# Order of the MLA transposes and of the third exponential in the attention steps of a two-layer diffusion backbone

### What is the reference?

```python
def _sdpa(q, k, v, scale):                       # MLA: 4 heads, 96 wide, values 64 wide
    s = jnp.einsum('bqhd,bkhd->bhqk', q, k).astype(F32) * scale
    p = jax.nn.softmax(s, axis=-1).astype(v.dtype)
    return jnp.einsum('bhqk,bkhd->bqhd', p, v)

def _diff_sdpa(q1, q2, k1, k2, v, scale, lam):   # 4 heads, two score maps 64 wide, values 128 wide
    p1 = jax.nn.softmax(jnp.einsum('bqhd,bkhd->bhqk', q1, k1).astype(F32) * scale, axis=-1)
    p2 = jax.nn.softmax(jnp.einsum('bqhd,bkhd->bhqk', q2, k2).astype(F32) * scale, axis=-1)
    return jnp.einsum('bhqk,bkhd->bqhd', (p1 - lam * p2).astype(v.dtype), v)
...
b_lat = _by_query_blocks(lambda q: _sdpa(q, kb_all, vb_all, scale_b), (qb,))
c_lat = _by_query_blocks(lambda a1, a2: _diff_sdpa(a1, a2, k1_all, k2_all, vc_all, scale_c, lam), (q1, q2))
```

### Which lines change?

On TensorE the MLA transposes of step c - 1 come ahead of its diff values. On ScalarE the outputs of the diff values of step c - 1 come behind the third exponential (the MLA scores) of step c, and in even steps behind the copy of the MLA probabilities as well. Waits and work stay the same.

```diff
@@ -1059,8 +1059,8 @@
                     if c < n_steps:
                         scores_mla(c)
                     if c:
+                        transposes_mla(c - 1)
                         values_diff(c - 1)
-                        transposes_mla(c - 1)
                     if c % 2 and c >= 3:
                         values_mla(L, c - 2)
 
@@ -1397,14 +1397,14 @@
                         high_mla(c - 3)
                     if c < n_steps:
                         exponential(c, 1)
-                    if c:
-                        out_diff(c - 1)
                     if c and c % 2 == 0:
                         probabilities_mla(c - 1)
                     if c < n_steps:
                         if c:
                             act.wait_ge(t_mla, st0 + c)
                         exponential(c, 2)
+                    if c:
+                        out_diff(c - 1)
                     if c % 2:
                         if c >= 3:
                             turn_inverse(c - 2)
```

### What did one profiled run look like?

How to read it: one execution, slowest core, us unless ns; L and a number is a source line. 1 busy time by engine, 2 the same in 40 slices (tenths; PEclk the granted TensorE clock), 3 DMA queues, 4 the chain that set the end, 5 groups by cost and what they waited for, 6 DMA issues and landing times.

```text
span 2872.9 us, 43910 instructions
## 1 busy us (share of the span) xinstructions
PE 2814.1 (98%) x16966; PEld 2422.1 (84%) x16966; DVE 1666.0 (58%) x3114; ACT 886.6 (31%) x1378; POOL 106.9 (4%) x82
## 2 busy tenths in 40 slices
PE   6999999999999999999999999999999999999998
PEld 4888888888866788888888888888889867898997
DVE  5876588743557578767777335433434566543443
ACT  4221122232366442211223322122233366422223
POOL 0000000025000000000000000000006000000000
PEclk8999999999999999999999999999999999999999
DMA  6443343423300134433432223221214300333332
GB/s 230 124 132 115 112 124 120 128 58 82 89 17 1 32 115 124 125 117 106 133 121 92 59 66 102 82 66 58 74 56 101 88 22 1 89 89 101 88 96 80
DMA packets 425677, 259.68 MB, mean 90 GB/s; under 512 B 27073, under 2 KB 418857, under 8 KB 425578
## 3 DMA queue, kind: packets, MB, share of 16 engines
q1 hardware_dynamic: 425072, 258.20, 30.3%
q10 hardware_dynamic: 506, 0.13, 0.0%
HBM read 251.88 MB, written 2.10 MB: 88 GB/s over the span
## 4 chain that ended last, share of the span: by engine, by line
PE 94%; DVE 3%; ACT 1%; issue 1%; DMA 1%; SPq 0%; DVEq 0%; ACTq 0%
PE pair L756 57%; PE pair L750 27%; PE pair L1049 2%; PE pair L1002 1%; PE pair L1017 1%; PE pair L1026 1%; PE pair L718 1%; PE pair L1034 1%; PE pair L979 1%; DVE n_lo L1541 0%; DVE mod_acc L1677 0%; DVE lo_w L1502 0%; PE pair L967 0%; PE pair L972 0%; DMA x_tok<-in_ctx 0%
## 5 line engine op out<-in xcount | busy, mean ns | idle before, releaser
L756 PE MATMUL pair<-n_hi,hi_w 128*128 128x260 f32 (+2 forms) x3456 | 847.0, 325 | 12.2 <-DVE n_lo L1541 6.6
L756 PE MATMUL pair<-n_hi,lo_w 128*128 128x258 f32 (+2 forms) x3456 | 842.4, 324 | 0.0
L756 PE MATMUL pair<-n_lo,hi_w 128*128 128x256 f32 (+1 forms) x3456 | 842.0, 324 | 0.0
L756 PEld LDWEIGHTS pair<-n_hi,hi_w 128*128 128x128 f32 x3456 | 531.9, 189 | 74.2 <-DVE lo_w L1502 6.6
L756 PEld LDWEIGHTS pair<-n_hi,lo_w 128*128 128x128 f32 x3456 | 534.3, 189 | 57.2
L756 PEld LDWEIGHTS pair<-n_lo,hi_w 128*128 128x128 f32 x3456 | 533.5, 189 | 56.2
L1502 DVE TENSOR_TENSOR lo_w<-raw_w,hi_w 128x1024 fp32r<-128x1024 f32 (+1 forms) x296 | 394.6, 1333 | 291.7 <-ACT hi_w L1138 290.9
L1138 ACT CAST hi_w<-raw_w 128x1024 fp32r<-128x1024 f32 (+1 forms) x296 | 328.9, 1111 | 661.4 <-PE pair L756 363.3
L1677 DVE SCALAR_TENSOR_TENSOR mod_acc<-mod_w,silu_c,mod_acc 128x256 f32<-128x256 f32 x896 | 364.6, 478 | 0.0
L1600 DVE TENSOR_TENSOR buf<-pair,rstd 128x512 f32<-128x512 f32 (+1 forms) x308 | 164.7, 570 | 305.5 <-PE pair L756 305.5
L750 PE MATMUL pair<-h_hi,hi_w 128*128 128x512 f32 x1232 | 338.9, 345 | 0.0
(11 more groups left out here) (194 smaller groups left out, 1925.0 us busy)
## 6 DMA issues: line engine op xcount, KB each, us to landing
raw_w<-in_ffn_w SPq DMA_DIRECT2D x176, 512.0 KB, 3.8
mod_w<-in_w_mod SPq DMA_DIRECT2D x64, 1024.0 KB, 5.1
raw_w<-in_ffn_w SPq DMA_DIRECT2D x64, 704.0 KB, 4.6
raw_w<-in_w_in SPq DMA_DIRECT2D x38, 512.0 KB, 4.1
raw_w<-in_w_out SPq DMA_DIRECT2D x16, 512.0 KB, 3.8
pro_scale<-in_w_mod SPq DMA_DIRECT2D x2, 2048.0 KB, 15.8
pro_shift<-in_w_mod SPq DMA_DIRECT2D x2, 2048.0 KB, 13.4
x_tok<-in_x SPq DMA_DIRECT2D x4, 512.0 KB, 5.5
```

The source lines that it names most:

```text
L756: mm = pe.matmul(pair[s][:, a:a + m], wt[:, k * P:(k + 1) * P], src[:, of(k):of(k) + m], start=opens, stop=closes)
```

### What were the times without the change?

| | |
|---|---|
| time, median of 3 runs | 2873.28 us (2872.22 to 2878.89) |
| the profiled execution: time / span | 2874.66 us / 2872.9 us |
| mean granted TensorE clock | 0.993 |
| TensorE busy (PE) | 2814.1 us, 98% |
| VectorE busy (DVE) | 1666.0 us, 58% |
| ScalarE busy (ACT) | 886.6 us, 31% |
| chain that ended last | PE 94%, DVE 3%, ACT 1%, issue 1%, DMA 1% |

### What was predicted before the run?

The prediction took TensorE to set the pace in attention steps. Fourteen odd steps losing 0.9 to 1.2 us (12.6 to 16.5), less at most 2.6 in context steps, gave +10 to +16: 2886 us, between 2880 and 2891.

### What happened to the run time?

About level: a run takes 0.35% more time than it did.

| | before | after |
|---|---|---|
| time, median | 2872.94 us (8 runs, 2872.12 to 2878.89) | 2883.27 us (8 runs, 2882.38 to 2888.03) |
| profiled span | 2872.9 us | 2881.5 us |
| mean granted TensorE clock | 0.993 | 0.994 |

The ratio is 1.0035, with a 95% interval of 1.0026 to 1.0045: slower by 10.3 us (7.5 to 12.9).

The account below looks back on a forecast made before the run.

Parts of the forecast that it names:

- its sum: Whole kernel: 12.6 to 16.5 us lost in odd steps, at most 2.6 back in context steps, together +10 to +16 us.
- Late outputs: Even attention steps: outputs end near 2350.03, after the third exponential, so the next diff scores end 0.9 to 1.2 us late.
- ScalarE's four pieces: Even step on ScalarE: second exponential 1.02 us, copy of MLA probabilities 0.69, third exponential 1.02, outputs 0.72.
- Fourteen places: Odd steps from the third on with 768 keys, seven per layer, each lose 0.9 to 1.2 us: 12.6 to 16.5.
- the rival that the prediction named: Second half's wait already met, only context steps gain: 2870.5 us; the outcome within 0.3% was given 0.2.
- Odd steps have time: Odd attention steps: MLA values on TensorE give ScalarE time enough, so late outputs there cost nothing.
- TensorE does the same work in another order: 768-key attention steps: MLA transposes wait for the same VectorE copy as diff values did, so TensorE's reordering brings nothing.
- Context steps: Layer 0's 256-key steps wait for ScalarE; in four the copy leaves the outputs' way, 0.66 us each, at most 2.6 back.

### Why was the prediction right, and where its sum was off?

**The main cause, shown.** The change is slower by 10.3 us because in the even attention steps ScalarE reaches the outputs of the diff values only after the copy of the MLA probabilities and the third exponential, while the program lets TensorE write the second half of the next step's diff scores only when those outputs are out of PSUM. TensorE idles for 0.84 us there, and the odd step's scores end 1.12 us later than they did. With the outputs put back ahead of the third exponential in the even steps alone, and all else of the change kept, the kernel took 2870.89 us, 3.2 less than the kernel before beside it. With ScalarE's part alone it took 25.3 us more; with TensorE's part alone 1.3 more, which its interval doesn't tell from nothing.

**Late outputs: right in mechanism, and in size partly by luck.** The prediction laid ScalarE's four pieces end to end from the trace of before and had the outputs end 7.7 us into the even step and the scores 0.9 to 1.2 us late. In the trace after they end at 7.42 (2354.25 less 2346.83), 0.27 sooner than laid out: there ScalarE's next instruction starts 0.90 us behind the start of the second exponential and 0.88 behind that of the third, where the prediction had 1.02 for each. But the even step had itself become 0.21 us shorter (5.67 for 5.88), which the prediction did not have, and the scores were 1.12 late; in an even step as long as before it would have been 0.91. The two errors nearly cancel. The time from the outputs' end to the end of the scores, taken from a row in which the same weight load had been released late by another wait, was put at 0.86 us; it was 2354.25 to 2355.11, 0.86.

The wait is there because the diff values' sums lie in the same PSUM bank as the second half of the scores, in columns of their own. The Trainium skill's page "PSUM — Partial Sum Buffer", section "PSUM bank collisions raise a hardware error", says that PSUM has to be guarded by bank and quadrant and not by address. No run here has that wait taken away.

**Fourteen places: right.** The prediction counted seven odd steps in each layer that would wait. The trace after has 14 such waits, seven in each layer, of 0.64 to 0.84 us, 11.3 us in all. So the rival that the prediction named, that the wait is already met when the second half comes up, did not hold.

**Odd steps have time: right.** The prediction said that late outputs cost nothing in odd steps, where the MLA values, 1.68 us of TensorE work, come before the next scores. In the trace after, the outputs of an odd step end at 2346.30, and the weights of the second half of the next diff scores load at 2347.52, behind another wait. The kernel that left the outputs late in odd steps only was not slower than the one before: 2870.89 us, and 2874.06 for the one before beside it.

**"TensorE does the same work in another order", so nothing is won: the step that failed.** The prediction put TensorE's new order at nothing; it gave back some 0.22 us a step, 6.3 us over the 14 pairs. The work is the same, but the order took away a wait. The diff values wait for the VectorE copy and also for the first exponential of the next step; of the two, the MLA transposes wait for that copy alone. On the timeline before, the copy (L1882) ends at 2345.68, the exponential's last instruction at 2345.84, and the weights of the diff values load 0.12 us after it, when the MLA scores were just done (2345.93):

```profile
2344.73 0.95 DVE L1882 COPY proj<-pair 128x768 f32<-128x768 f32 x1
...
2345.65 0.19 ACT L1358 ACTIVATION_READ_ACCUMULATOR buf<-pair,neg_max 128x1 f32 x1
2345.96 1.41 PEld L1049 LDWEIGHTS pair<-v_tok,proj 128*128 128x128 f32 x12 [0.43 <-DVE proj L1882]
```

On the timeline after, the transposes' weights load 0.11 us after the copy's end (2342.82) and before the MLA scores end (2343.07), and the diff values' weights load behind them without a break:

```profile
2341.87 0.95 DVE L1882 COPY proj<-pair 128x768 f32<-128x768 f32 x1
...
2342.93 0.64 PEld L1034 LDWEIGHTS pair<-ident,buf 128*128 128x128 f32 x6 [0.27 <-issue]
...
2343.54 1.42 PEld L1049 LDWEIGHTS pair<-v_tok,proj 128*128 128x128 f32 x12
```

Note that the row of before names the copy as the releaser of L1049, though the exponential ended later. Diff values and transposes together took 2.29 us before. With TensorE's new order they took 2.00 to 2.09, with either order of ScalarE's work, and with TensorE's order left alone they stayed at 0.06 + 1.58 + 0.67. That the first exponential is what held the diff values is read from these rows; no run took that wait away by itself. But the order as such is not what sets the time, since the kernel before has a step, early in layer 0, in which both waits were met sooner: the exponential ended at 828.30 and the copy at 828.50, ahead of the end of the MLA scores at 828.80. There the two groups took 2.02 us in the old order:

```profile
828.56 1.41 PEld L1049 LDWEIGHTS pair<-v_tok,proj 128*128 128x128 f32 x12 [0.16 <-DVE proj L1882]
```

```profile
827.51 1.29 PE pair L1017 x4
828.80 1.36 PE pair L1049 x12
830.16 0.66 PE pair L1034 x6
```

**Context steps: the bound held, far above what came.** At most 2.6 us was to come back in layer 0's steps with 256 keys, four times 0.66, since ScalarE's copy no longer stands behind the outputs there. (The figure of 2870.5 us for a kernel with this gain alone should be 2870.7: 2873.28 less 2.6.) By the chain of waits, from the last long copy of VectorE to the first long maximum behind the first group of context steps it was 17.34 us before (867.30 to 884.64) and 16.97 after (869.21 to 886.18); behind the second group, to the long run of L750 matmuls, it was 18.96 (935.76 to 954.72) and 18.60 (940.10 to 958.70). Together 0.7 us less.

**The sum again.** 14 x (1.12 less 0.45) - 0.7 = 8.7 us; the profiled spans differ by 8.6, the medians by 10.3 (7.5 to 12.9). Of the 8.6, the two attention stretches hold 8.0: layer 1's, from its first diff scores to the L750 matmuls behind it, took 111.95 us before (2317.79 to 2429.74) and 116.96 after (2321.36 to 2438.32), 5.0 more where the sum has 4.7; layer 0's took 144.14 (810.58 to 954.72) and 147.13 (811.57 to 958.70), 3.0 more where the sum has 4.0. In the first 52 us or so of layer 0's the granted clock was 0.93 before and 0.97 after, so the sum is not exact to a microsecond.

That the number fell into the range is in part luck. With its own terms as measured, 14 x 1.12 less 0.7, the prediction would have had +15.0. The 6.3 us that TensorE's new order gave back, and that it had put at nothing, bring this to 8.7, just below its sum of +10 to +16; the range of 2880 to 2891 was a little wider than that sum, whose lower end came from a loss of 0.9 for the 1.12 measured and from 2.6 us of return for the 0.7 measured. That the kernel would be slower, and by which wait, was not luck.

### What carries over to other kernels?

Before an instruction is moved back in an engine's list, look for every wait on its result, and above all for one that only guards a buffer: the result itself (here the outputs) was not needed soon, but the bank was. Lay the engine's instructions end to end from the trace, with the pitch from start to start, and compare with when the other engine's instruction comes up; where work alternates in two kinds of steps, do so for both, as the same move was free in one and cost 1.12 us in the other. When two groups of matmuls change places, compare their lists of waits as well: the group whose waits are met sooner goes first, so that its weight loads can run under the matmuls ahead of it.

### What did the runs show of the hardware?

Two groups of the same 18 matmuls took 2.29 us in one order and 2.00 to 2.09 us in the other, at a granted clock of 1.00, with no more than 0.06 us of the difference listed as idle time. In the faster order the weight load began 0.14 us before the matmuls ahead of it ended (2342.93 and 2343.07), in the slower one 0.03 us after (2345.96 and 2345.93). The Trainium skill's page "TensorE: Matmul & The Clock Gate", section "Step-by-step: what each phase is for", says that TensorE can pull a weight load ahead of matmuls in flight; the first of these rows agrees, by 0.14 us, and the second shows what it is worth where a wait holds the load back. What goes with the time is this lead, and not the order: in the old order, too, the two groups took 2.02 us where the load began 0.24 us ahead (828.56 and 828.80, kernel before), and with ScalarE's part of the change alone 2.06 us at a lead of 0.21 (2343.38 and 2343.59) and 2.19 at a lead of 0.09 (2350.16 and 2350.25).
